# Two column halves of the PE array for the sample tokens' value products in a two-layer decoder step

### What is the reference?

```python
def mix_even(xn, past, lb, w_in, ...):
    hq, hf, hi, hgate, nq, kcr, vcr, ksr, vsr, kwr, vwr, ng = split_cols(xn @ w_in, EVEN_WIDTHS)
    o_h, s_fin = hgrn2_scan(hq, log_f, hi, s0)          # s_fin: one 64 x 64 state of each sample and head
    ...
    kc = rms_norm(nsa_compress(cmp_all[:, :, 0], ...), qk_norm[1])   # block keys
    vc = nsa_compress(cmp_all[:, :, 1], ...)
    o_c, o_s = nsa_cmp_sel(q, q_pos, kc, vc, slc_all[:, :, 0], slc_all[:, :, 1], rel_bias)
    o_w = window_attn(q, win_all[:, :, 0], win_all[:, :, 1], q_pos, k_pos_win, rel_bias)
    ...
def mix_odd(xn, past, w_in, ...):
    q, k, v = split_cols(xn @ w_in, ODD_WIDTHS)
```

### What was edited?

The sample block of the value products becomes two products of 128 columns for each weight tile, one written to partitions 0 to 63 and one to partitions 64 to 127 of the same bank; its eviction becomes two, and the factors of the sample tokens are computed on both partition halves. In the sample loop, window scores and selection scores alternate between the wide queries and the third head's. The HGRN sample states of heads 4 to 7 move to the third and fourth raw group, two in each. The last step of the block keys, one pass over both halves in prompt turn 2, becomes one half in turn 4 and the other in turn 6.

```diff
--- before.py
+++ after.py
@@ -569,9 +569,7 @@
             act.wait_ge(ms_ready.sem, k + 1)
             nc.scalar.activation(rstds[k % 2], ps[:, bank, 0:TOK], ACT.Sqrt, bias=eps[:]).then_inc(rt_ready.sem, 1)
             if k % 4 == 1:
-                nc.scalar.activation(rstd_t[:, 0:2], ps[:, bank, TOK:TOK + 4:2], ACT.Sqrt, bias=eps[:])
-                nc.scalar.activation(rstd_t[0:64, 2:3], ps[0:64, bank, TOK + 4:TOK + 5], ACT.Sqrt, bias=eps[0:64])\
-                    .then_inc(tok_ready.sem, 1)
+                nc.scalar.activation(rstd_t[:], ps[:, bank, TOK:TOK + 6:2], ACT.Sqrt, bias=eps[:]).then_inc(tok_ready.sem, 1)
 
         def pe_stats(pe, k):
 
@@ -580,9 +578,9 @@
                 pe.wait_ge(const_loaded.sem, 16 * N_CONST)
             pe.wait_ge(sq_summed.sem, 3 * k + 3)
             if k % 4 == 1:
-                for tt, w in ((0, P), (1, P), (2, 64)):
+                for tt, r, w in ((0, 0, P), (1, 0, P), (2, 0, 64), (2, 64, 64)):
                     for a in range(2):
-                        nc.tensor.matmul(ps[0:w, bank, TOK + 2 * tt:TOK + 2 * tt + 2], sq_sum[:, a, tt * P:tt * P + w],
+                        nc.tensor.matmul(ps[r:r + w, bank, TOK + 2 * tt:TOK + 2 * tt + 2], sq_sum[:, a, tt * P:tt * P + w],
                                          ones_d[:, 0:2], start=(a == 0), stop=(a == 1))
             for a in range(2):
                 last = nc.tensor.matmul(ps[:, bank, 0:TOK], ones_d[:], sq_sum[:, a, :], start=(a == 0), stop=(a == 1))
@@ -594,8 +592,7 @@
             chain(nc.vector.reciprocal(rstds[k % 2], rstds[k % 2]))
             if k % 4 == 1:
                 tok_ready.wait(dve)
-                chain(nc.vector.reciprocal(rstd_t[:, 0:2], rstd_t[:, 0:2]))
-                chain(nc.vector.reciprocal(rstd_t[0:64, 2:3], rstd_t[0:64, 2:3]))
+                chain(nc.vector.reciprocal(rstd_t[:], rstd_t[:]))
             chain.settle()
 
         def dve_x_mask(dve, k, t, chain):
@@ -1418,11 +1415,15 @@
                 pe.wait_ge(w_loaded[slot].sem, 16 * (n // 2 + 1))
                 pe.wait_ge(evac.sem, n - 1)
                 norms = values_norms(which, j)
-                for tt, rows in ((0, P), (1, P), (2, 64)):
+                for tt in range(3):
                     for k in range(DT):
-                        last = nc.tensor.matmul(ps[0:rows, 2 * slot + tt // 2, TP * (tt % 2):TP * (tt % 2) + TP],
-                                                xn[:, k, tt * P:tt * P + rows], ring[:, slot, k * TP:(k + 1) * TP],
-                                                start=(k == 0), stop=(k == DT - 1))
+                        for c in range(2) if tt == 2 else ():
+                            last = nc.tensor.matmul(ps[64 * c:64 * c + 64, 2 * slot + 1, 0:P], xn[:, k, TP:TOK],
+                                                    ring[:, slot, k * TP + P * c:k * TP + P * c + P],
+                                                    start=(k == 0), stop=(k == DT - 1))
+                        if tt < 2:
+                            last = nc.tensor.matmul(ps[:, 2 * slot, TP * tt:TP * tt + TP], xn[:, k, tt * P:tt * P + P],
+                                                    ring[:, slot, k * TP:(k + 1) * TP], start=(k == 0), stop=(k == DT - 1))
                     if tt == 2:
                         last.then_inc(chunk_done.sem, 1)
                     if which == "odd":
@@ -1475,8 +1476,10 @@
                 for tt in range(2):
                     chain(nc.vector.tensor_scalar(dst[:, tt, TP * j:TP * j + TP], ps[:, 2 * slot, TP * tt:TP * tt + TP],
                                                   rstd_t[:, tt:tt + 1], None, ALU.mult))
-                nc.vector.tensor_scalar(dst[0:64, 2, TP * j:TP * j + TP], ps[0:64, 2 * slot + 1, 0:TP],
-                                        rstd_t[0:64, 2:3], None, ALU.mult).then_inc(evac.sem, 1)
+                chain(nc.vector.tensor_scalar(dst[0:64, 2, TP * j:TP * j + P], ps[0:64, 2 * slot + 1, 0:P],
+                                              rstd_t[0:64, 2:3], None, ALU.mult))
+                nc.vector.tensor_scalar(dst[0:64, 2, TP * j + P:TP * j + TP], ps[64:P, 2 * slot + 1, 0:P],
+                                        rstd_t[64:P, 2:3], None, ALU.mult).then_inc(evac.sem, 1)
 
         def dve_even(dve, chain):
             dve_rstd(dve, 1, chain)
@@ -1627,7 +1630,7 @@
                     if g == 5:
                         last.then_inc(cm_out.sem, 1)
                     if j == 0:
-                        for hh in ((0, 1), (2, 3), (4,), (5,), (6,), (7,))[g]:
+                        for hh in ((0, 1), (2, 3), (4, 5), (6, 7), (), ())[g]:
                             pe_hgrn_sample_state(pe, hh)
                     elif g == 3:
                         pe_compress_keys_values(pe, j - 1)
@@ -1890,13 +1893,24 @@
                 if t >= 2:
                     dve.wait_ge(pa_o.sem, t - 1)
                 nc.vector.tensor_copy(ppt[0:16, t % 2, 512:640], ps[0:16, 6 + t % 2, P:2 * P]).then_inc(pa_ptc.sem, 1)
+            def last_keys(x):
+                j = NB // 2 - 1
+                dve.wait_ge(cm_rt.sem, j + 1)
+                chain(nc.vector.reciprocal(ksq[:, x, 0:P], ksq[:, x, 0:P]))
+                chain.settle()
+                mine = kc[:, x, P * j:P * j + P]
+                last = nc.vector.scalar_tensor_tensor(mine, mine, small[:, 1:2], ksq[:, x, 0:P], ALU.mult, ALU.mult)
+                if x:
+                    last.then_inc(cm_done.sem, 1)
+                else:
+                    chain(last)
             logits(0)
             dve_compress_values(dve, NB // 2 - 1, chain)
             for t, (c, g, a) in enumerate(TURNS):
                 if t + 1 < len(TURNS):
                     logits(t + 1)
-                if t == 2:
-                    dve_compress_keys(dve, NB // 2 - 1, chain)
+                if t in (4, 6):
+                    last_keys(t // 2 - 2)
                 s, hh, nk = t % 3, HEADS[2 * c + g], P * (a + 1)
                 dve.wait_ge(pa_ex.sem, t + 1)
                 chain(nc.vector.reciprocal(pst[:, s, 8:11], pst[:, s, 4:7]))
@@ -1969,9 +1983,8 @@
                 if b >= 3:
                     pe.wait_ge(kv_odd_loaded[b % 3].sem, 16 * (PAGES // 2) * (b // 3))
                 for r in range(2):
+                    half = slice(64 * r, 64 * r + 64)
                     nc.tensor.matmul(ps[0:64, 2 + r, 0:256], qb[:, b, :], win[:, 256 * r:256 * r + 256], start=True, stop=True)
-                for r in range(2):
-                    half = slice(64 * r, 64 * r + 64)
                     nc.tensor.matmul(ps[64:96, 2 + r, 0:256], qb2[half, b, :], win[half, WIN:WIN + 256], start=True, stop=True)
                 for x, t in enumerate((T_KS, T_KW)):
                     c = slice(256 + 64 * x, 320 + 64 * x)
```

### What does the profiler show before the change?

The page is one execution under the profiler, slowest core; times in us unless marked ns, Lnnn a source line. Parts: engine busy times, 40 slices in busy tenths (PEclk is TensorE's granted clock), DMA queues, the critical chain, the costliest instruction groups (busy, mean ns, idle before and its releaser), DMA issues.

```text
span 1867.1 us, 28208 instructions
## 1 busy us (share of the span) xinstructions
PE 1760.8 (94%) x11304; PEld 1511.5 (81%) x11304; DVE 1053.5 (56%) x1514; ACT 560.9 (30%) x814; POOL 154.3 (8%) x155
## 2 busy tenths in 40 slices
PE   6999999999989998999999999999999866999998
PEld 6999986777777764579999978999977534999996
DVE  6777623545644555537776537776614835777652
ACT  5333320102214442314433224343301312444321
POOL 1000020000110112200000111110100001000010
PEclk9999998999989798999999999999999888999999
DMA  5435463212351402526676316667333542444422
GB/s 180 157 137 188 155 195 130 91 57 109 116 175 55 153 1 103 210 86 249 238 262 229 138 68 239 233 242 267 143 139 116 242 174 97 144 148 161 160 107 73
DMA packets 48814, 287.80 MB, mean 154 GB/s; under 512 B 7492, under 2 KB 18400, under 8 KB 24640
## 3 DMA queue, kind: packets, MB, share of 16 engines
q1 hardware_dynamic: 43184, 236.26, 35.5%
q0 software_dynamic: 5552, 50.46, 7.4%
HBM read 280.51 MB, written 41.62 MB: 173 GB/s over the span
## 4 chain that ended last, share of the span: by engine, by line
PE 82%; DVE 9%; ACT 3%; DMA 3%; issue 2%; POOL 0%; POOLq 0%; SPq 0%; DVEq 0%; ACTq 0%
PE ps L701 15%; PE ps L702 15%; PE ps L703 15%; PE ps L713 6%; PE ps L1375 6%; PE ps L1423 4%; PE ps L2277 2%; DVE w_lo L692 2%; ACT w_hi L686 2%; PE ps L1624 2%; PE ps L1299 2%; DVE mem L680 1%; PE ps L1797 1%; DMA live<-in_w_fi 1%; PE ps L1598 1%
## 5 line engine op out<-in xcount | busy, mean ns | idle before, releaser
L701 PE MATMUL ps<-x_hi,w_hi 128*128 128x320 f32 x1408 | 439.2, 312 | 29.8 <-DVE w_lo L692 23.2
L702 PE MATMUL ps<-x_lo,w_hi 128*128 128x320 f32 x1408 | 437.6, 311 | 0.0
L703 PE MATMUL ps<-x_hi,w_lo 128*128 128x320 f32 x1408 | 437.5, 311 | 0.0
L692 DVE TENSOR_TENSOR w_lo<-live,w_hi 128x2048 fp32r<-128x2048 f32 (+1 forms) x120 | 300.6, 2505 | 180.8 <-ACT w_hi L686 180.8
L686 ACT ACTIVATE w_hi<-mem 128x2048 fp32r<-128x2048 f32 (+1 forms) x120 | 250.3, 2086 | 259.7 <-DVE mem L680 259.7
L701 PEld LDWEIGHTS ps<-x_hi,w_hi 128*128 128x128 f32 x1408 | 266.6, 189 | 34.8 <-DVE w_lo L692 25.6
L702 PEld LDWEIGHTS ps<-x_lo,w_hi 128*128 128x128 f32 x1408 | 266.7, 189 | 0.0
L703 PEld LDWEIGHTS ps<-x_hi,w_lo 128*128 128x128 f32 x1408 | 266.6, 189 | 0.0
L701 PE MATMUL ps<-act_hi,w_hi 128*128 128x320 f32 x704 | 219.0, 311 | 6.5 <-DVE w_lo L692 6.5
L702 PE MATMUL ps<-act_lo,w_hi 128*128 128x320 f32 x704 | 218.2, 310 | 0.0
L703 PE MATMUL ps<-act_hi,w_lo 128*128 128x320 f32 x704 | 218.1, 310 | 0.0
(11 more groups left out here) (389 smaller groups left out, 2020.4 us busy)
## 6 DMA issues: line engine op xcount, KB each, us to landing
live<-in_w_fi SPq DMA_DIRECT2D x88, 1024.0 KB, 4.8
live<-in_w_fo SPq DMA_DIRECT2D x32, 1408.0 KB, 6.2
mem<-in_dil SPq DMA_DIRECT2D x16, 1152.0 KB, 11.0
out_old_dil<-in_old_dil POOLq DMA_DIRECT2D x8, 2032.0 KB, 9.2
live<-in_w_even SPq DMA_DIRECT2D x12, 1024.0 KB, 4.8
live<-in_w_gate SPq DMA_DIRECT2D x8, 1024.0 KB, 4.8
out_old_dil<-in_old_dil POOLq DMA_DIRECT2D x8, 1008.0 KB, 7.5
mem<-in_slc SPq DMA_DIRECT2D x32, 192.0 KB, 4.1
```

Of the source, the lines that this page charges most:

```text
L692: nc.vector.tensor_tensor(w_lo[:, slot, 0:w], ring[:, slot, 0:w], w_hi[:, slot, 0:w].bitcast(F32), ALU.subtract).then_inc(w_split.sem, 1)
L701: nc.tensor.matmul(out, wh, hi, start=first_k, stop=False)
L702: nc.tensor.matmul(out, wh, lo, start=False, stop=False)
L703: return nc.tensor.matmul(out, wl, hi, start=False, stop=last_k)
```

### How fast was the old version?

| what | before |
| --- | --- |
| median of 3 runs | 1870.74 us (1853.32 to 1877.85) |
| profiled execution, its time / its span | 1868.77 us / 1867.1 us |
| TensorE busy | 1760.8 us, 94% of the span |
| VectorE / ScalarE / GpSimd busy | 1053.5 / 560.9 / 154.3 us |
| value products L1423, full blocks / sample block | 50.6 us (x224) / 25.7 us (x112) |
| even value stage, 436.8 to 497.6 us | TensorE 60.80 us busy, VectorE 36.05 us |
| odd value stage, 1418.6 to 1456.2 us | TensorE 37.51 us busy, VectorE 24.84 us |
| sample loop, 722 to 792 us | TensorE 65.04 us busy, VectorE 34.93 us |

### Faster or slower?

The edit saved 1.0% of the run time.

| what | before | after |
| --- | --- | --- |
| median | 1873.89 us (1853.32 to 1877.85, 4 runs) | 1847.32 us (1844.57 to 1850.13, 4 runs) |
| ratio to before, 95% interval | 1 | 0.9898 (0.9852 to 0.9943) |
| span of the profiled execution | 1867.1 us | 1844.2 us |
| TensorE busy | 1760.8 us | 1748.0 us |
| VectorE / ScalarE / GpSimd busy | 1053.5 / 560.9 / 154.3 us | 1055.7 / 560.4 / 154.3 us |

What follows compares the result with a forecast made beforehand. TensorE was taken to bound the kernel where the change acts. Terms 11.5 - 0.5 (added column sums, split eviction) + 4 + 0.5 gave about 15 us, from 1870.7 to 1855 us, range 1843 to 1871.

Steps and rivals of the forecast that it cites:

- the value halves: Third block of each value chunk: about 1.75 to 1.9 us in place of 3.5, 11.5 us saved over seven chunks.
- the alternation of the sample scores: Sample loop: scores from 1.88 + 0.99 to about 2.15 us, window scores perhaps 0.5 us less; 4 us counted.
- the two moves: Paired HGRN states save under 1 us, entered as 0.5 us; split of the last block-key step, roughly nothing.
- VectorE followed: Value stages: VectorE is busy for less than the stage and should follow the shorter TensorE work.
- two column groups run side by side: Basis for halves: about two products run at once, from 1.36 against 1.88 us and 84 attention-output instructions in 2.11 us.
- Half of that saving lost to page loads: Sample loop: it also waits for cache pages, 4.81 us in one place, so half of 8 x 1.2 us counted: 4 us.
- HGRN states "under 1 us": Raw groups: the paired sample states save under 1 us, entered in the sum as 0.5 us.
- Key step "roughly nothing": Prompt turns: splitting the last block-key step gives roughly nothing.
- the way to the other side: Halves share one port and run in turn with twice the loads, later block keys stall prompt: some 1878 us; slower: 0.02.

### Why was the prediction right, and where it was not?

The kernel was forecast at 1855 us, 0.8% below before, and took 1847.32 us, 1.0% below. That the sum was near is in good part luck. Of its terms only the value halves came out; the alternation of the sample scores had the wrong sign, and the two moves that were put at 0.5 us and at nothing gave about what the alternation lost and more.

**What made the kernel faster** is first the split of the sample tokens' value products into two column halves: 11.4 us alone (ratio 0.9939, 0.9908 to 0.9970), seen as 10.9 us in the two value stages. Then come the earlier HGRN states (11 us off the stretch between the first raw group and the prompt; with that one line alone 0.9878 of the time before, 0.9818 to 0.9938) and, less surely, the split of the last key step (with the step put back in one piece the change reaches 0.9967, 0.9934 to 1.0000, in place of 0.9898, 0.9852 to 0.9943). The alternation of the sample scores costs part of that: without it the sample attention is 4 us shorter and the ratio 0.9849 (0.9796 to 0.9901), 9 us less if taken at the middles, though the intervals overlap. The parts taken alone come to 1.7% where the whole has 1.0%, so these sizes are rough.

A good part of it is the clock. Span times mean granted clock, an estimate of the span at full clock, falls from 1793 us (19 runs before) to 1783 us (4 runs of the change), so 10 us are work and waits; the other 12 or so come from a mean clock of 0.966 in place of 0.960. The forecast had no term for the clock.

- **Value halves: right.** The claim was that a 64-token block in two halves of 128 columns takes 1.75 to 1.9 us in place of 3.5, since products in different column groups had been seen side by side in the HGRN states and the attention outputs. It takes 1.90 us; the two value stages shorten by 6.4 and 4.5 us, for a forecast of 11.5 less 0.5. VectorE followed, as its 36 busy us in a stage of 61 had promised. The evidence was thinner than the claim: the HGRN row, 1.36 us against 1.88 for as many instructions in one group, shows a factor of 1.4, and only the attention outputs show about two. The Trainium skill, TensorEngine Tiling (Array Packing), Performance Considerations, gives 2x column tiling for such a weight width; the trace agrees, with 1.90 us against 3.60.

- **Alternating the scores: wrong sign.** The step that failed is the one from "two column groups run side by side" to "so do these". In all examples that it rested on the neighbours had one shape. Here a product of 128 rows by 64 columns alternates with one of 64 rows by 32 columns, and all eight instructions run one by one: 3.94 us for a sample's selection scores, where the old order took 2.87, because in it the two 64-row products of the third head ran beside each other. Padding the third head to 128 rows by 64 columns, in the same alternating order, brought the eight down to 1.93 us, so it is the difference in shape that keeps them apart; whether rows or width is not shown. The profile before could have told: it had these two shapes in alternation at the sample tokens' own keys, one after another, eight instructions of 64 moving columns in 0.98 us. The Trainium skill, TensorEngine Tiling (Array Packing), Key Properties, says that changing the tiling mode, unlike changing the tile, drains the engine; the traces are in line with it, with 3.94 us for two shapes and 1.93 for one, but they show the lost overlap and not a drain by itself.

- **Half of that saving lost to page loads: the idea right, the size not.** The forecast kept half of 8 x 1.2 us, which is 4.8, as 4. With scores that do overlap, the kernel took 1841.36 us, against 1842.37 without any alternation: two samples last about 20 us in both, with TensorE waiting 0.9 to 2.6 us at a time for cache pages. The scores of one shape save 8 us of span times clock, but the loop's waits grow and its clock falls (0.84 in place of 0.93 over the loop), and the time keeps nothing of it.

- **HGRN states "under 1 us": mis-sized by more than ten.** The term counted TensorE's own time only, which fell by about 2 us (two slots of 1.0 us). But VectorE works through a list, and adding the last state stood ahead of the mask on the bias table (3.27 us) and of the first block sums, for which TensorE waited 4.6 us near 541 us, to go on at half clock. With the states two groups earlier this list ends while TensorE still has raw groups to multiply: its idle time in the stretch fell from 8.5 to 3.0 us, and the mean clock there rose from 0.92 to 0.97. The chain of waits of the kernel before passes there from TensorE to VectorE and back, but the forecast had priced the moved products alone.

- **Key step "roughly nothing": right on the work, silent on the clock.** In one piece the step holds VectorE for 2.2 us in turn 2, and TensorE waits 1.85 us there; in two pieces, where the clock holds, TensorE waits twice 0.91 us, as much in sum. What differs is the clock: behind the one long wait TensorE's granted clock was 0.50 for 10 to 27 us in all four traces with the step in one piece, and the prompt turns took 92 to 100 us. With the step in two pieces the clock stayed at 1.00 behind the waits in two traces of four (86 and 88 us) and fell for about 14 us in the others (93 us). By the middles of the ratios the whole change loses 13 us without the split; the key split alone, on the kernel before, gave 0.9967 (0.9926 to 1.0008), no clear difference. So a gain from the split is likely, and its size open.

- **The range and the way to the other side.** 1843 to 1871 us held the time. The counter-case named, halves that run one after another, did not come for the values; products that run one after another did come, for the scores. Later block keys that stall the prompt turns did not come.

What stays open: what decides whether the clock falls after the shorter wait, since it fell in two kernels whose prompt code is that of the whole change, and why the mean clock with the states line alone is as high as 0.9685 (0.960 before), by which its timed gain (12 to 34 us) exceeds what its stretch shows (11 us).

### What carries over to other kernels?

Before alternating products over column groups, check that both have the same rows and the same width in the array; if not, pad the smaller one or keep equal shapes next to each other, and look in the profile for a place where such a pair already runs. When a change moves work in time, follow the list of the engine that consumes it (here VectorE) to what stands behind it, rather than price the moved work itself. And price a wait of TensorE by the granted clock in the stretch after it, not by its own length: here about the same 1.8 us of waiting, in one piece or in two, went with prompt turns of 96 or 90 us, on the average of four traces each.

### What did the runs show of the hardware?

- Two products of 128 rows by 64 columns in the two column halves start in the same hundredth of a microsecond and cost 0.48 us a pair of instructions; 128 by 64 next to 64 by 32 cost 0.49 to 0.50 us each, one after the other, although their columns do not meet either.
- TensorE's granted clock fell to 0.50 (1.2 GHz) after a wait of 1.84 or 1.85 us in all four traces that have one at the start of the prompt, and in two of the four where the wait was 0.91 or 0.92 us; there it stayed at 0.50 for 10 to 27 us of unbroken work.
- The times of one kernel scatter with the mean granted clock of the run: before, from 1851.92 us at 0.968 to 1879.17 us at 0.956, with span times clock between 1788 and 1796 us.
